# ScalarE takes each gate tile one event later in its order

## The chip, the cores and the metric

The kernel runs on the 8 cores of one Trainium2 chip, every core with the same program and its own share of the tokens. The metric is the device time of the slowest core in microseconds (us). Before the change it is 2263.07 us, the median of 3 runs (2262.09 to 2264.25).

## What is computed

Two layers of an encoder over prompt rows and over a few new rows of running streams. Layer 0 mixes with two kinds of attention, and each output is gated by silu of a projected gate. The change touches only how that gate is made.

```python
fq, fk, fv, fz, logf_p, sq, sk, sv, sz = ab_project(rmsnorm(hp, norm0_g), w_in0, b_forget)
fo = fox_prompt(fq, fk, fv, logf_p)      # softmax attention with forget terms
so = sb_prompt(sq, sk, sv)               # stick-breaking attention
mix = jnp.concatenate([fo * jax.nn.silu(fz), so * jax.nn.silu(sz)], axis=-1)
hp = hp + jnp.einsum('bsn,nd->bsd', mix, w_out0)
...
def sb_core(q, k, v, qpos, kpos):
    z = jnp.einsum('bqhd,bkhd->bhqk', q, k).astype(jnp.float32) * ATTN_SCALE
    before = kpos[None, :] < qpos[:, None]
    log_stay = jnp.where(before, jax.nn.log_sigmoid(-z), 0.0)
    after = lax.cumsum(log_stay, axis=3, reverse=True) - log_stay
    a = jnp.where(before, jnp.exp(jax.nn.log_sigmoid(z) + after), 0.0)
    return jnp.einsum('bhqk,bkhd->bqhd', a.astype(v.dtype), v)
```

Layer 1 (a projection, a spatial gating over chunks of 128 rows, an output projection) and the final norm follow; nothing there is changed.

## The kernel before

Layer 0 works through 8 groups of two heads: groups 0 to 3 are stick-breaking, 4 to 7 are forgetting attention ("fox"). Each group has 28 steps: 24 prompt steps (one block of keys against 512 queries or fewer) and 4 stream steps. Between the steps stand tiles, the projections of this group's gates and of the next group's keys, values and queries. One table, PLAN, lists the events of a group in one order, and every engine walks through it (pe_window, act_window, dve_window, pool_window, sp_window) and does its own part of each event. So each engine has a fixed program order, written out by hand, and semaphores join the engines.

The events, for step number x:

- Z x, scores. PE multiplies queries and keys (L1033, with a mask matmul L1036 where the block lies on the diagonal). In a stick-breaking group ScalarE then takes Exp of each of the two halves (L1054, act_scores_sb).
- C x, suffix sums, stick-breaking only. PE adds them to the scores (L1114 to L1121). ScalarE takes Exp of the sums, which are the weights (L1134, act_weights_sb), and then the softplus of step x+1 (L1068).
- V x, values. PE multiplies weights and values (L1153; fox L1304). VectorE works at the end of a half of 512 queries: L1173 multiplies the 512 output columns by the gates. PE's first values of the next half wait for that (semaphore s_so). Stream steps have such an end of their own (L1167; fox L1333 on VectorE, behind Ln and Exp of the row sums on ScalarE, L1317 and L1319).
- tile. PE projects into one of three banks, banks[T % 3], and waits until the tile three before it has left the bank (wait_bank). Tile kinds G and H are gates. The others are kept by VectorE (L794 to L826), and some are also copied out by ScalarE (L883).

A gate tile takes three activations on ScalarE, Exp, Ln and Exp (L861, L863, L865), which give one over one plus exp(-z) in the buffer gtmp, and then a product on VectorE (L843, or L838 for kind H), which multiplies the bank by gtmp and frees both:

```python
act.wait_ge(s_pt, T + 1)
...
act.wait_ge(s_gm, GATE_NO[T])
...
act.activation(out=gtmp[:, 0:n], in_=bk[:, 0:n], func=AF.Exp, scale=-1.0).then_inc(s_gs, 1)
...
dve.wait_ge(s_gs, 3 * GATE_NO[T] + 3)
```

VectorE already takes a gate's product late: behind its part of the next tile, or ahead of the next gate or of the next V event that ends a half or is a stream's (dve_window).

A stick-breaking group has 6 gates. In the order of PE (and of PLAN) each one stands directly ahead of a Z event:

| gate | event behind it | what follows |
|---|---|---|
| 1 | Z1 | C0, two tiles, Z2 |
| 2 | Z3 | V1, C2, a tile, Z4 |
| 3 | Z5 | V3, C4, two tiles, Z6 (stream) |
| 4 | Z8 | V6 (stream), C7, two tiles, Z9 |
| 5 | Z10 | V8 (end of a half), C9, a tile, Z11, V9 |
| 6 | Z13 (stream) | V11, C12, two tiles, Z14 |

PE may write the scores of step n only when the weights of step n-2 are made (it waits for s_a), so Z4 waits for the weights of step 2, and Z11 for those of step 9. A fox group has 10 gates, each followed in PLAN by another tile, by an event in which ScalarE has nothing to do, or, once in the whole program, by a stream's V event: gate H2 of group 7, followed by V6, then Z8, V7, Z9.

The functions that the diff touches, and what calls them:

Of the kernel before, what the change touches and what calls it, by code (L numbers as in the profile page):

```python
# [111 lines left out]
TILE = []  # L112
# [155 lines left out]
def tile_rows(i):  # L268
    return 128 if i < 16 else 64
# [24 lines left out]
def build_program():  # L294
# [41 lines left out]
    with st:  # L336
# [32 lines left out]
        def bank_bf(i):  # L369
            return banks[i][:, :].bitcast(BF16)  # L370
# [210 lines left out]
        def act_norm0(act, p):  # L581
            for k in (range(3) if p == 0 else (p + 2,)):
                if k > 16:
                    continue
                rows = tile_rows(NORM_ORDER[k])
                r = ssq[0:rows, k:k + 1]
                act.wait_ge(s_xt[k % 4], 16 * (k // 4 + 1))
                act.activation(out=junk0[0:rows, :], in_=xt[k % 4][0:rows, :], func=AF.Square,
                               accum_out=r).then_inc(s_rstd, 1)
                act.wait_ge(s_rstd, 3 * k + 1)  # L590
                act.activation(out=r, in_=r, func=AF.Ln, scale=1.0 / D, bias=1e-6).then_inc(s_rstd, 1)
                act.wait_ge(s_rstd, 3 * k + 2)
                act.activation(out=r, in_=r, func=AF.Exp, scale=-0.5).then_inc(s_rstd, 1)

        def act_forget(act, part):
            if part == 0:
                act.wait_ge(s_lga, 17)
                for j, (r0, r1, t0, t1) in enumerate(LGP):
                    v = lg[r0:r1, t0:t1, :]
                    act.activation(out=v, in_=v, func=AF.Exp, scale=-1.0).then_inc(s_lge, 1)  # L600
                    act.wait_ge(s_lge, 2 * j + 1)
                    act.activation(out=v, in_=v, func=AF.Ln, bias=1.0).then_inc(s_lge, 1)
# [247 lines left out]
        def act_tile(act, T):  # L850
            kind, g, hh, i = TILE[T]
            bk = banks[T % 3]
            if kind in "GH":
                n = 256 if kind == "H" else GCH[i][1] - GCH[i][0]
                k = 3 * GATE_NO[T]
                act.wait_ge(s_pt, T + 1)
                if k:
                    act.wait_ge(s_gm, GATE_NO[T])
                else:
                    act.wait_ge(s_Fs, 16)  # L860
                act.activation(out=gtmp[:, 0:n], in_=bk[:, 0:n], func=AF.Exp, scale=-1.0).then_inc(s_gs, 1)  # L861
                act.wait_ge(s_gs, k + 1)
                act.activation(out=gtmp[:, 0:n], in_=gtmp[:, 0:n], func=AF.Ln, bias=1.0).then_inc(s_gs, 1)  # L863
                act.wait_ge(s_gs, k + 2)
                act.activation(out=gtmp[:, 0:n], in_=gtmp[:, 0:n], func=AF.Exp, scale=-1.0).then_inc(s_gs, 1)  # L865
            elif kind == "M":
                act.wait_ge(s_pt, T + 1)
                act.activation(out=mixT[:, GROUPS[g][1] + hh, i:i + 512], in_=bank_bf(T % 3)[:, 0:512], func=AF.Copy
                               ).then_inc(s_ea, 1)
            elif T in OUT_NO:  # L870
                n = OUT_NO[T]
                rows = tile_rows(i)
                act.wait_ge(s_pt, T + 1)
                act.wait_ge(s_ed, DVE_EV[T])
                if STG_USE[n]:
                    act.wait_ge(s_stg[STG_BUF[n]], 16 * STG_USE[n])
                if i == 16:
                    for h in range(2):
                        ins = act.activation(out=stg[STG_BUF[n]][0:64, 128 * h:128 * h + 128], in_=bk[64 * h:64 * h + 64, 0:128],
                                             func=AF.Copy)  # L880
                    ins.then_inc(s_ea, 1)
                else:
                    act.activation(out=stg[STG_BUF[n]][0:rows, :], in_=bk[0:rows, 0:256], func=AF.Copy).then_inc(s_ea, 1)  # L883

                if g == 0:
                    act.wait_ge(s_ea, ACT_EV[T])
                    store_tile(act, T)

        def store_tile(eng, T):
            kind, g, hh, i = TILE[T]  # L890
            n = OUT_NO[T]
            rows = tile_rows(i)
            m, h0 = GROUPS[g]
            name = out_names[m][kind == "V"]
            dst = okv[name][i * 128:(i + 1) * 128, :] if i < 8 else okv[name + "_s"]
            eng.dma_start(out=dst[:, h0 * 128:h0 * 128 + 256], in_=stg[STG_BUF[n]][0:rows, :]).then_inc(s_stg[STG_BUF[n]], 16)
# [143 lines left out]
        def act_scores_sb(act, g, s):  # L1040
            kind, hh, base, pp = STEPS[1][s]
            n = NSTEP * g + s
            o = sb_banks(g, s)
            lo, hi, nr = (step_lo(base, pp), 512, 128) if kind == "p" else (0, 256, 64)
            parts = ((128, slice(lo, hi)), (128, slice(lo, hi))) if kind == "p" else ((128, slice(0, 256)), (64, slice(0, 32)))
            if n == 0:
                act.wait_ge(s_F2, 1)
                act.wait_ge(s_G2, 1)
                act.wait_ge(s_lfo, 32)
            for z, (rows, cs) in enumerate(parts):  # L1050
                act.wait_ge(s_z, 2 * n + z + 1)
                if n:
                    act.wait_ge(s_sp, 2 * (n - 1) + z + 1)
                act.activation(out=ubuf[z][0:rows, cs], in_=o[z][0:rows, cs], func=AF.Exp).then_inc(s_e, 1)  # L1054

        def act_softplus_sb(act, g, s):
            kind, hh, base, pp = STEPS[1][s]
            n = NSTEP * g + s
            lo = step_lo(base, pp) if kind == "p" else 0
            parts = ((128, slice(lo, 512)), (128, slice(lo, 512))) if kind == "p" else ((128, slice(0, 256)), (64, slice(0, 32)))  # L1060
            if n >= 2:
                act.wait_ge(s_c, 2 * (n - 1))
                g2, s2 = divmod(n - 2, NSTEP)
                if (g2, s2) in SUM_NO and SUM_NO[g2, s2]:
                    act.wait_ge(s_S, SUM_NO[g2, s2])
            for z, (rows, cs) in enumerate(parts):
                act.wait_ge(s_e, 2 * n + z + 1)
                act.activation(out=spb[n % 2][z][0:rows, cs], in_=ubuf[z][0:rows, cs], func=AF.Ln, bias=1.0).then_inc(s_sp, 1)  # L1068
# [240 lines left out]
        def act_values_fox(act, g, s):  # L1309
            kind, hh, base, pp = STEPS[0][s]  # L1310
            if kind == "c":
                T = STREAM_TILE[g, s]
                j = 4 * (g - NSB) + TILE[T][2]
                act.wait_ge(s_pt, T + 1)
                if j:
                    act.wait_ge(s_ed, DVE_EV[STREAM_DONE[4 * NSB + j - 1]])
                act.activation(out=rowf, in_=banks[T % 3][:, 64:96], func=AF.Ln).then_inc(f_rs, 1)  # L1317
                act.wait_ge(f_rs, 2 * j + 1)
                act.activation(out=rowf, in_=rowf, func=AF.Exp, scale=-1.0).then_inc(f_rs, 1)  # L1319
# [61 lines left out]

        def act_window(act, g):
            sb = g >= 0 and g < NSB
            for what, x in PLAN[g]:
                if what == "tile":
                    act_tile(act, x)
                elif what == "N":
                    act_norm0(act, x)
                elif what == "L":
                    act_forget(act, x)  # L1390
                elif what == "Z" and sb:
                    act_scores_sb(act, g, x)
                    if x == 0:
                        act_softplus_sb(act, g, 0)
                elif what == "Z":
                    act_scores_fox(act, g, x)
                elif what == "C":
                    act_weights_sb(act, g, x)
                    if x + 1 < NSTEP:
                        act_softplus_sb(act, g, x + 1)  # L1400
                elif what == "V" and not sb:
                    act_values_fox(act, g, x)

        def ends_or_stream(g, s):
            kind, hh, base, pp = STEPS[GROUPS[g][0]][s]
            return kind == "c" or pp == (0 if GROUPS[g][0] else 7 if base else 3)
# [746 lines left out]
        @block.scalar  # L2153
        def _(act):
            act_constants(act)
            for g in range(-1, 8):
                act_window(act, g)
            join(act, 1)
            act_out0(act)
            act_layer1(act)  # L2160
            act_out1(act)
# [118 lines left out]
```

## Time and profile before

| what | value |
|---|---|
| median of 3 runs | 2263.07 us |
| the profiled execution | 2265.41 us |
| its span on the slowest core (7) | 2263.8 us |
| spans of the 8 cores | 2249.7 to 2263.8 us |
| granted TensorE clock, mean of a core | 0.987 to 0.990 |
| PE busy | 2169.8 us, 96% |
| ScalarE (ACT) busy | 792.0 us, 35% |
| VectorE (DVE) busy | 639.1 us, 28% |
| GpSimd (POOL) busy | 438.4 us, 19% |

The profiled execution is 2.3 us above the median. In the profile PE is TensorE's matmuls and PEld its weight loads, "L861" is a line of the kernel, and a row of the timeline gives start, duration, engine, line and form; in brackets stands how long the engine sat idle before it and what it waited for. The stick-breaking groups run from about 148 to 706 us of the span, the fox groups from there to 1145 us, layer 1 after that.

### The profile page before, as it was taken

The page shows a single profiled execution, that of the slowest core. Times are in us where ns is not written, and L with a number is a line of the kernel's source. Part 1 is how long each engine was busy: PE and PEld are TensorE (multiplying, and loading weights), DVE is VectorE, ACT ScalarE, POOL GpSimd, SP SyncE. Part 2 cuts the span into 40 slices and gives each one's busy share as a digit, 9 for nine tenths or more (in the row PEclk, how much of TensorE's full clock was granted, in tenths as well). Part 3 has the DMA queues.
Part 4 walks back from the last instruction along what each step waited for, and adds up shares of the span by engine and source line. Part 5 has one row for each costly group of instructions (what it writes and reads, how often), then busy time and mean ns, then how long its engine had stood idle before and what let it go on. Part 6 is the DMA issues. An engine that isn't in the chain of part 4 may idle for free.

```text
span 2263.8 us, 51127 instructions; the slowest of 8 cores (2249.7 to 2263.8 us)
## 1 busy us (share of the span) xinstructions
PE 2169.8 (96%) x18188; PEld 1520.9 (67%) x18188; DVE 639.1 (28%) x1365; ACT 792.0 (35%) x2269; POOL 438.4 (19%) x603
## 2 busy tenths in 40 slices
PE   5799999999999999999799999999999999999998
PEld 4566766667667777778644788886666666655564
DVE  4641111111112444444524300033322212211114
ACT  4425555555554434343612355550000000001111
POOL 1013323223232111110110011142332322310000
PEclk9899999999999999999989999999999999999999
DMA  9843444435445564647984443436644545427454
GB/s 231 219 79 56 89 76 86 77 51 93 75 80 89 86 118 72 116 79 128 151 192 168 113 72 66 76 57 99 100 78 65 92 80 91 75 52 138 104 119 158
DMA packets 107390, 228.95 MB, mean 101 GB/s; under 512 B 16784, under 2 KB 42000, under 8 KB 101392
## 3 DMA queue, kind: packets, MB, share of 16 engines
q0 software_dynamic: 63936, 142.63, 40.0%
q1 hardware_dynamic: 40176, 80.66, 11.5%
q8 instruction: 161, 2.64, 0.5%
q10 hardware_dynamic: 3040, 2.39, 0.3%
q14 instruction: 77, 0.63, 0.1%
HBM read 331.48 MB, written 36.77 MB: 163 GB/s over the span
## 4 chain that ended last, share of the span: by engine, by line
PE 90%; DMA 3%; ACT 3%; issue 2%; DVE 1%; ACTq 0%; POOL 0%; DVEq 0%; SPq 0%; POOLq 0%
PE bank L1844 21%; PE bank L782 15%; PE bank L769 13%; PE bank L1780 10%; PE bank L2084 10%; PE bank L1553 5%; PE bank L1033 1%; DMA arena<-xall 1%; PE bank L1114 1%; PE bank L1153 1%; PE bank L1121 1%; PE bank L1304 1%; PE bank L1224 1%; PE bank L1119 1%; DMA o_sv<-arena 1%
## 5 line engine op out<-in xcount | busy, mean ns | idle before, releaser
L1844 PE MATMUL bank<-arena 128*128 128x368 bf16 (+1 forms) x3072 | 477.6, 317 | 0.0
L782 PE MATMUL bank<-arena 128*128 128x256 bf16 (+1 forms) x3584 | 420.6, 275 | 20.1 <-ACT arena L883 8.2
L1844 PEld LDWEIGHTS bank<-arena 128*128 128x128 bf16 x3072 | 297.9, 98 | 169.3
L782 PEld LDWEIGHTS bank<-arena 128*128 128x128 bf16 x3584 | 348.5, 98 | 78.0 <-issue 23.4
L769 PE MATMUL bank<-arena 128*128 128x368 bf16 (+3 forms) x1792 | 307.5, 326 | 1.5 <-DVE arena L838 1.5
L769 PEld LDWEIGHTS bank<-arena 128*128 128x128 bf16 x1792 | 163.8, 98 | 121.3 <-issue 3.1
L1780 PE MATMUL bank<-arena 128*128 128x256 bf16 x2048 | 227.8, 274 | 0.0
L2084 PE MATMUL bank<-arena 128*128 128x448 bf16 (+2 forms) x1280 | 222.5, 337 | 0.0
L1780 PEld LDWEIGHTS bank<-arena 128*128 128x128 bf16 x2048 | 200.3, 98 | 25.5 <-issue 0.4
L460 POOL DMA_DIRECT2D arena<-w_in x192 | 104.9, 563 | 545.2 <-PE bank L1777 296.5
L1890 ACT ACTIVATE arena<-bank 128x368 bf16<-128x368 f32 (+1 forms) x96 | 38.5, 473 | 439.9 <-PE bank L1844 439.9
L2084 PEld LDWEIGHTS bank<-arena 128*128 128x128 bf16 x1280 | 124.9, 98 | 96.4 <-issue 0.3
L1973 DVE SCALAR_TENSOR_TENSOR arena<-bank,arena 128x512 f32<-128x512 f32 x64 | 45.1, 747 | 365.2 <-PE bank L1827 365.2
L1272 ACT ACTIVATE arena<-arena 128x512 bf16<-128x512 f32 (+1 forms) x192 | 107.8, 607 | 111.7 <-DVE arena L1247 109.8
L1748 POOL TENSOR_TENSOR arena<-arena 128x1088 bf16<-128x1088 f32 x32 | 71.7, 2242 | 351.6 <-ACT arena L1890 351.6
L1054 ACT ACTIVATE arena<-bank 128x512 f32<-128x512 f32 (+3 forms) x224 | 91.5, 459 | 112.4 <-PE bank L1036 78.3
L1553 PE MATMUL bank<-arena 128*128 128x512 bf16 x512 | 113.9, 384 | 1.2 <-DVEq L490 1.2
L1134 ACT ACTIVATE arena<-bank 128x512 bf16<-128x512 f32 (+3 forms) x224 | 91.5, 466 | 45.3 <-PE bank L1121 31.2
L1247 DVE TENSOR_TENSOR arena<-bank,arena 128x512 f32<-128x512 f32 (+1 forms) x192 | 98.2, 552 | 31.5 <-PE bank L1227 17.9
L808 DVE CAST arena<-bank 128x256 bf16<-128x256 f32 x128 | 54.2, 423 | 183.1 <-PE bank L782 183.1
L1089 POOL TENSOR_TENSOR arena<-arena 128x256 f16<-128x256 f16 (+1 forms) x64 | 62.0, 968 | 225.6 <-ACT arena L1068 225.4
L1068 ACT ACTIVATE arena<-arena 128x512 f16<-128x512 f32 (+3 forms) x224 | 99.2, 503 | 0.0
(195 smaller groups left out, 2159.6 us busy)
## 6 DMA issues: line engine op xcount, KB each, us to landing
arena<-w_in POOLq DMA_DIRECT2D x320, 256.0 KB, 8.7
arena<-xall SPq DMA_DIRECT2D x24, 1024.0 KB, 9.9
arena<-w_out POOLq DMA_DIRECT2D x12, 896.0 KB, 16.4
arena<-csk POOLq DMA_DIRECT2D x16, 512.0 KB, 5.8
arena<-csv POOLq DMA_DIRECT2D x16, 512.0 KB, 5.5
arena<-cfk POOLq DMA_DIRECT2D x16, 512.0 KB, 7.1
arena<-cfv POOLq DMA_DIRECT2D x16, 512.0 KB, 9.4
arena<-w_out POOLq DMA_DIRECT2D x8, 1024.0 KB, 16.0
```

Source lines behind the costliest of these rows:

```text
L460: pool.dma_start(out=v[:, 4 * q:4 * q + 4, 0:256], in_=src[:, 1024 * q:1024 * q + 1024].rearrange("p (c n) -> p c n", c=4)).then_inc(s_sla ...
L769: ins = pe.matmul(out=bk[:, 0:c1 - c0], lhsT=w[:, c, hh * 128:(hh + 1) * 128], rhs=hT[:, c, c0:c1], start=(c == 0), stop=(c == 15))
L782: ins = pe.matmul(out=bk[0:rows, 0:264 if n == 1 else 256], lhsT=hT[:, c, t0:t0 + rows], rhs=w[:, c, :], start=(c == 0), stop=(c == 15))
L1054: act.activation(out=ubuf[z][0:rows, cs], in_=o[z][0:rows, cs], func=AF.Exp).then_inc(s_e, 1)
L1068: act.activation(out=spb[n % 2][z][0:rows, cs], in_=ubuf[z][0:rows, cs], func=AF.Ln, bias=1.0).then_inc(s_sp, 1)
L1134: act.activation(out=abuf[n % 2][z][0:rows, cs], in_=o[z][0:rows, cs], func=AF.Exp).then_inc(s_a, 1)
L1247: dve.tensor_tensor(out=ubuf[z][:, lo:512], in0=o[z][:, lo:512], in1=Frow[fox_half(g, hh, base) % 2][:, lo:512], op=ALU.subtract).then_inc ...
L1272: act.activation(out=abuf[s % 2][z][:, lo:512], in_=ubuf[z][:, lo:512], func=AF.Exp, bias=Fneg[:, kb, h0 + hh:h0 + hh + 1], scale=1.0).the ...
L1553: ins = pe.matmul(out=banks[4 + t % 4][0:rows, :], lhsT=mixT[:, hd, i * 128:i * 128 + rows], rhs=wo(hd, q), start=(hd == 0), stop=(hd == 15))
L1780: ins = pe.matmul(out=bk[0:rows, 0:256], lhsT=h1T[:, c, i * 128:i * 128 + rows], rhs=w[:, c, :], start=(c == 0), stop=(c == 15))
L1844: ins = pe.matmul(out=o, lhsT=slab[:, k, wc], rhs=h1T[:, k, t0:t1], start=(k == 0), stop=(k == 15))
L2084: ins = pe.matmul(out=banks[OUT1_BANKS[t % 8]][0:rows, 0:n], lhsT=gT_view(c)[:, i * 128:i * 128 + rows], rhs=out1_slab(j)[:, c, :], start= ...
```

## The change

act_window keeps a gate tile back by one event. When it meets a gate it remembers it; at the next event it does that event's own work first and the gate behind it, unless the next event is a tile, in which case the gate goes first. Two consecutive gates therefore keep their order. No other engine's order is touched, no instruction is added or dropped, and no wait changes what it waits for.

```diff
         def act_window(act, g):
             sb = g >= 0 and g < NSB
+            gate = None
             for what, x in PLAN[g]:
-                if what == "tile":
+                held, gate = gate, None
+                if what == "tile" and held is not None:
+                    act_tile(act, held)
+                    held = None
+                if what == "tile" and TILE[x][0] in "GH":
+                    gate = x
+                elif what == "tile":
                     act_tile(act, x)
...
                 elif what == "V" and not sb:
                     act_values_fox(act, g, x)
+                if held is not None:
+                    act_tile(act, held)
```

Of the 64 gates 25 come to stand elsewhere: the 24 of the stick-breaking groups, and one in fox group 7.

ScalarE in group 0 at gate 1, which stands ahead of Z1; L1054 is the Exp of scores, L1134 the Exp that makes the weights, L861 to L865 the gate:

```order
 L1054 ACTIVATE arena<-bank 128x128 [waits sb_scores_made]
 L1068 ACTIVATE arena<-arena 128x128 [waits sb_exp_made] x2
+L1054 ACTIVATE arena<-bank 128x256 [waits sb_scores_made,sb_softplus_made] x2
 L861 ACTIVATE arena<-bank 128x352 [waits proj_tile_made,own_F_rows_stored]
 L863 ACTIVATE arena<-arena 128x352 [waits gate_act_steps]
 L865 ACTIVATE arena<-arena 128x352 [waits gate_act_steps]
-L1054 ACTIVATE arena<-bank 128x256 [waits sb_scores_made,sb_softplus_made] x2
 L1134 ACTIVATE arena<-bank 128x128 [waits sb_suffix_summed] x2
 L1068 ACTIVATE arena<-arena 128x256 [waits sb_exp_made] x2
```

The two Exp of step 1's scores have moved ahead of the gate's three activations; the weights of step 0 stay behind both.

ScalarE in group 0 at gate 5, ahead of Z10:

```order
 L1068 ACTIVATE arena<-arena 128x128 [waits sb_exp_made]
+L1054 ACTIVATE arena<-bank 128x256 [waits sb_scores_made,sb_softplus_made] x2
 L861 ACTIVATE arena<-bank 128x368 [waits proj_tile_made,gate_made]
 L863 ACTIVATE arena<-arena 128x368 [waits gate_act_steps]
 L865 ACTIVATE arena<-arena 128x368 [waits gate_act_steps]
-L1054 ACTIVATE arena<-bank 128x256 [waits sb_scores_made,sb_softplus_made] x2
 L1134 ACTIVATE arena<-bank 128x128 [waits sb_values_added,sb_suffix_summed]
 L1134 ACTIVATE arena<-bank 128x128 [waits sb_suffix_summed]
```

The same exchange: the scores' Exp first, then the gate, then the weights of step 9.

ScalarE in fox group 7 at gate H2, ahead of the stream event V6 (L1317, L1319) and of Z8 (L1272 with 128 columns):

```order
 L1272 ACTIVATE arena<-arena 128x256 [waits fox_exponents_made]
-L861 ACTIVATE arena<-bank 128x256 [waits proj_tile_made,gate_made]
-L863 ACTIVATE arena<-arena 128x256 [waits gate_act_steps]
-L865 ACTIVATE arena<-arena 128x256 [waits gate_act_steps]
 L1317 ACTIVATE arena<-bank 128x32 [waits proj_tile_made,tile_kept_dve]
 L1319 ACTIVATE arena<-arena 128x32 [waits fox_stream_sums_act_steps]
+L861 ACTIVATE arena<-bank 128x256 [waits proj_tile_made,gate_made]
+L863 ACTIVATE arena<-arena 128x256 [waits gate_act_steps]
+L865 ACTIVATE arena<-arena 128x256 [waits gate_act_steps]
 L1272 ACTIVATE arena<-arena 128x128 [waits proj_tile_made,fox_exponents_made]
```

The gate's three activations have moved behind the two of the stream's row sums, which wait for PE's stream values.

## Rows read from the trace of the kernel before

**Rows 1.** The page's part 4, the chain that ended last, shares by engine.

```profile
PE 90%; DMA 3%; ACT 3%; issue 2%; DVE 1%; ACTq 0%; POOL 0%; DVEq 0%; SPq 0%; POOLq 0%
```

**Rows 2.** Waits of PE: line, releaser, us in total, times, longest us.

```profile
PE bank L1033 <- ACT arena L1134: 9.8, 13, 1.4
...
PE bank L1304 <- DVE arena L1354: 4.9, 2, 3.4
```

**Rows 3.** Timeline, group 0 at gate 1.

```profile
153.08 0.47 ACT L861 ACTIVATE arena<-bank 128x352 f32<-128x352 f32 x1 [4.06 <-DMA f_scr<-arena]
...
154.62 0.64 ACT L1054 ACTIVATE arena<-bank 128x256 f32<-128x256 f32 x2
...
155.15 0.45 ACT L1134 ACTIVATE arena<-bank 128x128 bf16<-128x128 f32 x2
...
155.74 0.32 PE L1033 MATMUL bank<-arena 128*128 128x384 bf16 x1 [0.69 <-ACT arena L1134]
```

**Rows 4.** Timeline, group 1 at gate 2.

```profile
303.88 0.22 PE L1036 MATMUL bank<-arena 128*128 128x128 bf16 x1
...
303.98 0.47 ACT L861 ACTIVATE arena<-bank 128x352 f32<-128x352 f32 x1 [1.48 <-PE bank L769]
...
307.50 0.59 PE L1033 MATMUL bank<-arena 128*128 128x512 bf16 x2 [0.30 <-ACT arena L1134]
```

**Rows 5.** Timeline, group 1 at gate 5.

```profile
342.84 0.22 PE L1036 MATMUL bank<-arena 128*128 128x128 bf16 x1
...
343.04 0.48 ACT L861 ACTIVATE arena<-bank 128x368 f32<-128x368 f32 x1 [1.28 <-PE bank L769]
...
344.82 0.54 DVE L843 TENSOR_TENSOR arena<-bank,arena 128x368 bf16<-128x368 f32 x1 [5.58 <-ACT arena L865]
...
345.28 0.68 DVE L1173 TENSOR_TENSOR arena<-bank,arena 128x512 bf16<-128x512 f32 x1
...
345.75 0.32 PE L1033 MATMUL bank<-arena 128*128 128x384 bf16 x1 [1.42 <-ACT arena L1134]
...
346.18 0.22 PEld L1153 LDWEIGHTS bank<-arena 128*128 128x128 bf16 x2
```

**Rows 6.** Timeline, group 1 at Z12, where ScalarE sat ready for the scores.

```profile
351.80 0.22 PE L1036 MATMUL bank<-arena 128*128 128x128 bf16 x1
...
352.17 1.09 ACT L1054 ACTIVATE arena<-bank 128x512 f32<-128x512 f32 x2 [2.58 <-PE bank L1036]
```

**Rows 7.** Timeline, group 1 behind gate 3: weights of step 4, then PE's Z6.

```profile
318.52 1.09 ACT L1134 ACTIVATE arena<-bank 128x512 bf16<-128x512 f32 x2
...
319.91 0.10 PEld L998 LDWEIGHTS bank<-arena 128*128 128x128 bf16 x1
```

**Rows 8.** Timeline, fox group 7 at gate H2.

```profile
1100.11 0.38 ACT L861 ACTIVATE arena<-bank 128x256 f32<-128x256 f32 x1 [0.22 <-PE bank L782]
...
1100.82 0.36 PE L988 MATMUL bank<-arena 128*128 128x32 bf16 x8
...
1101.10 0.42 ACT L865 ACTIVATE arena<-arena 128x256 f32<-128x256 f32 x1
...
1101.42 0.18 ACT L1317 ACTIVATE arena<-bank 128x32 f32<-128x32 f32 x1
...
1101.62 0.42 DVE L838 TENSOR_TENSOR arena<-bank,arena 128x256 bf16<-128x256 f32 x1 [1.99 <-ACT arena L865]
...
1101.69 0.23 ACT L1319 ACTIVATE arena<-arena 128x32 f32<-128x32 f32 x1
...
1102.56 0.49 DVE L1247 TENSOR_TENSOR arena<-bank,arena 128x128 f32<-128x128 f32 x2
...
1103.00 0.38 PE L1224 MATMUL bank<-arena 128*128 128x512 bf16 x1 [1.09 <-DVE arena L1247]
```

**Rows 9.** Windows in group 7: busy us of PE, PEld, DVE, ACT, POOL, granted clock, DMA.

```profile
1109.30:1112.00 2.70, 2.66 (x24) 2.56 (x25) 1.47 (x4) 1.74 (x4) 0.00 (x0) 0.50 1.00 155
1103.00:1106.00 3.00, 2.89 (x24) 2.05 (x24) 1.34 (x3) 2.19 (x5) 0.09 (x1) 1.00 0.97 128
```

## The prediction

> **What bounds the kernel.** I began with the chain that ended last [rows 1]: PE is 90% of it, ScalarE 3% and VectorE 1%. So moved activations cost or bring time only where PE then waits longer or shorter for ScalarE or VectorE. The list of PE's waits [rows 2] shows how little of that there is. In the stick-breaking groups the scores (L1033) wait for the weights (L1134) 13 times, 9.8 us in all. The timeline puts nine of the 13 just behind a gate: once behind gate 1 of group 0, four times behind gate 2, four times behind gate 5. The other four stand far from any gate. Then I read the timeline at each place where the order of instructions moved, and asked three things: when the gate's tile and the next scores reach ScalarE, what ScalarE does before the weights, and what VectorE has queued behind the gate's product.
>
> **What moves.** Nothing is added or removed, no DMA is issued by the moved step, and the queues of SP and POOL keep their order. 25 of 64 gates move: in the 24 stick-breaking ones "gate, scores' Exp, weights" becomes "scores' Exp, gate, weights". The same five activations stand ahead of the weights either way. What changes is the start: the gate's tile is ready first, and now ScalarE waits for the scores that PE makes behind it. And the gate's product on VectorE comes later by the whole Exp pair. Each place in turn:
>
> **Gate 2, four groups.** The gate started at 303.98. The first half's scores end with the mask matmul, 303.88 + 0.22 = 304.10 [rows 4]. From such an end to the Exp, where ScalarE sat ready, it is 352.17 - (351.80 + 0.22) = 0.15 us [rows 6]. So the Exp starts at 304.25, and the block of five runs 0.27 later than before. PE already waits here for the weights (0.30 us of idle at 307.50), so it pays in full: 4 x 0.27 = +1.08.
>
> **Gate 5, four groups.** The first scores end at 342.84 + 0.22 = 343.06, the Exp starts at 343.21, and the gate had started at 343.04: the weights come 0.17 later [rows 5]. VectorE fares worse. The gate's product L843 (344.82) stood on ScalarE's last gate activation with 5.58 us of idle before it. It now comes after the Exp pair too, which takes 155.15 - 154.62 = 0.53 for this form [rows 3]. So L843 is late by 0.17 + 0.53 = 0.70. Behind it in VectorE's order stands L1173, which ends the half of 512 queries, and PE's first values of the next half wait for that. L1173 ended at 345.28 + 0.68 = 345.96 and PE's weight load for those values came at 346.18, 0.22 later, though the scores ahead of it were issued: I read this as already waiting for L1173. Then PE is late by the larger of 0.17 and 0.70: 4 x 0.70 = +2.80. The lower end is 0.17 each, if VectorE was not yet the last to arrive; the upper is 0.87, both in a row. I take 0.70: the weights that those values need had already let Z11 start at 345.75, so L1173 is the only thing left that could hold them.
>
> **Gate 3, four groups.** The weights of step 4 ended at 318.52 + 1.09 = 319.61, and PE's stream scores Z6 loaded at 319.91 [rows 7]. They wait for these weights and for the cache, two waits as at gate 5. With the weights 0.22 later (between gates 5 and 2) and the 0.22 from end to load of gate 5, the load comes at 320.05, 0.14 later: 4 x 0.14 = +0.56. Lower end nothing, upper end the full 0.22 each.
>
> **Gates 4, 6, and 1 outside group 0.** PE waits at none of them. Two tiles stand between the gate's step and the next scores, and they cover some 0.2 us on the weights and about 1.3 us on the gate's product (that and an Exp pair of 1.09 [rows 6]), which frees the bank. I take nothing. If that cover is gone somewhere, it costs a part of the shift, 0.1 each as at gate 3, +1.1 for all eleven, which goes into the range. The softplus and POOL's sums are also late by the same 0.2 and lie under those tiles. Where PE waits for the softplus (behind gate 2) it is the same delay, already counted.
>
> **Gate 1 of group 0.** Here the gate waits for something else, the stored rows of F: ScalarE sat idle for 4.06 us until 153.08 [rows 3], while the scores of step 1 were long made. Their Exp now runs inside that idle time. The weights come 0.53 earlier, and PE had 0.69 us of idle to give back: -0.53.
>
> **Gate H2 of group 7.** Before, the gate ran at 1100.11 and the stream's Ln and Exp (L1317, L1319) behind it [rows 8]. Now they go first and must wait for PE's stream values, which end at 1100.82 + 0.36 = 1101.18. Add 0.15 to start (1101.33), 0.27 from L1317 to L1319 (1101.60), 0.23 for it less the 0.10 by which neighbours overlap (L1317 started at 1101.42, L865 ended at 1101.52): the gate starts at 1101.73. From its first start to its last end it took 1101.52 - 1100.11 = 1.41, then 0.10 to the product L838: 1103.24 instead of 1101.62, or +1.62. Queued behind L838 on VectorE are the stream's product and the exponents of Z8 (L1247, 1102.56), and PE waited for those already (1.09 us of idle, 1103.00). So PE pays +1.62, and its idle time grows to 2.7 us. The lower end is 0 (PE's own wait would have to lie elsewhere), the upper is below.
>
> After a wait of 3.43 us for L1354 (the longer of the two in rows 2) the granted clock is 0.50, the lower level of 1.2 GHz, while it was 1.00 just before [rows 9]. The Trainium skill, "TensorE: Matmul & The Clock Gate", Part 1, says that the clock is halved when the engine has been idle for a while and comes back only after sustained work, so a longer wait can cost more than itself. The trace agrees at the wait of 3.43. By that rule the sum would be larger by the rival below; by the rows at 1103 (1.09 us idle, clock 1.00) it would not.
>
> **Sum:** 1.08 + 2.80 + 0.56 - 0.53 + 1.62 = +5.53 us. The profiled execution took 2265.41, so it would take 2270.9. It lies 2.3 above the median of the runs, which goes from 2263.07 to **2268.6**. All eight cores run this program with the same waits, and the work behind the groups follows PE, so the slowest core shifts by the sum.
>
> About 0.2% (4.5 us) is what a measurement of this kernel can tell from no change. The bound is at 2267.6.
>
> **Rivals.**
>
> *Hidden on VectorE.* L1173 is not what PE's values wait for, and Z6 does not wait. Then gate 5 costs 0.17 and gate 3 nothing: 1.08 + 0.68 - 0.53 + 1.62 = +2.85, 2265.9, within 0.2%. For it: no row calls L1153 a wait. Against it: the gap of 0.22. Chance 0.20.
>
> *The clock falls in group 7.* With 2.7 us of idle instead of 1.09 the clock is at half when PE resumes at 1103. PE's busy time in the next 3 us is 2.89 [rows 9]; at half clock it is up to twice that, and the next chain runs over the gate tile made there: up to +2.9, so 2271.5. For it: the clock is at 0.50 some 6 us later. Against it: the wait is still shorter than 3.43. Chance 0.15.
>
> *ScalarE fills its idle time everywhere, and the kernel is faster.* The mechanism is that of gate 1 in group 0. The scores' Exp runs while the gate is not ready, and the weights come 0.53 earlier at all nine gates where PE waits: 9 x 0.53 = -4.8, 2258.3. It decides from the point where a gate's tile reaches ScalarE more than 0.53 behind the scores. Against it: at gates 2 and 5 ScalarE starts the gate before the scores are made [rows 4, 5]. Chance 0.03.
>
> That the change does nothing is ruled out by the order: 25 gates do move. But 39 of 40 fox gates keep their place, so nothing of its own is to be expected between 706 and 1090 us.
>
> **How the numbers follow.** The forecast has 0.62, the rivals 0.20, 0.15 and 0.03. The forecast's own range is 2267 to 2270; a tenth of its chance lies under the bound. Slower by over 0.2%: 0.57 + 0.15 = 0.72. Within: 0.05 + 0.20 = 0.25. Faster: 0.03. The range goes from just under the first rival, 2265.5, to the second with some of the uncovered gates, 2271.8.
>
> **What would show it.** Right: idle before L1033 behind gate 1 of group 0 falls from 0.69 to about 0.16; behind gate 2 it grows from 0.30 to about 0.57, behind gate 5 from 1.42 to about 1.6, with a new wait of about 0.5 of L1153 for L1173; L1224 in group 7 waits about 2.7. Wrong: no wait at L1153 (first rival), a clock of 0.5 right after 1103 (second), or weights earlier than before at gate 5 (third).

## The result and the profile after

The changed kernel took 2270.81 us, the median of five of its 7 runs (2268.66 to 2272.8), against 2264.25 for the kernel before in 7 runs. The ratio is 1.003, with a 95% interval from 1.0019 to 1.0041; that is 4.3 to 9.3 us slower, in the middle 6.8. The prediction was +5.53 and 2268.6, with a range of 2265.5 to 2271.8. The direction was right and the size was too small, and one mechanism stood with the rivals that belonged in the sum. In some executions of every kernel two or more cores ran at a lower clock for a long stretch: the medians and stretches here leave such executions and cores out (after the change those of 2349.05 and 2603.8 us), while the ratios leave out only the slowest of them, which widens their intervals.

| | before | after |
|---|---|---|
| median of runs | 2264.25 | 2270.81 |
| profiled execution | 2265.41 | 2271.89 |
| span of core 7 in it | 2263.8 | 2267.4 (2261.9 to 2270.3 on the eight) |
| first to last L1033 (stick-breaking), median core | 557.8 | 563.6 |
| last L1033 to the output projection (fox groups), median core | 440.0 | 443.3 |
| from there to the end | 1115.3 to 1118.1 | 1115.3 to 1115.7 |

The three lower rows are worked out from the start times of single lines on each core. I use them from here on, because they are sharper than the total. The first L1033 comes between 135.0 and 147.8 us on the eight cores of before, ahead of anything that the change touches, and that scatter is in every total. Inside the stick-breaking stretch the cores of before differ by 1.3 us only (557.4 to 558.7), and those of after by 0.4 (563.4 to 563.8), but for core 4 with 567.0. So the change costs 5.8 us in the stick-breaking groups and 3.3 in the fox groups, and the rest is 0.7 shorter, 8.4 in all. The mean span of a core says the same: 2265.7 us over the runs of the changed kernel, 2257.5 over 35 further runs of the kernel before, 8.2 apart. The slowest core, which sets the time, moved by 6.6 only; why it moved less than the mean is not shown.

The chain that ended last, of after, by engine. PE has the same 90% as before [rows 1]:

```profile
PE 90%; DMA 3%; ACT 2%; issue 2%; DVE 1%; POOL 0%; ACTq 0%; DVEq 0%; POOLq 0%; SPq 0%
```

PE's waits, core 7 of after: line, releaser, us in total, times, longest.

```profile
PE bank L1033 <- ACT arena L1134: 11.2, 12, 1.6
...
PE bank L1224 <- DVE arena L1247: 5.3, 5, 2.6
PE bank L1304 <- DVE arena L1354: 4.9, 2, 3.4
PE bank L1153 <- DVE arena L1173: 1.8, 4, 0.5
```

Against [rows 2] the scores' wait for the weights has one place less (gate 1 of group 0), but 1.4 us more in all. The wait of L1224 has grown to 2.6. And there is a wait that before did not have, L1153 for L1173, once in each stick-breaking group. The prediction had foretold all three, the last two with nearly these numbers. Gate 2 shows it in group 0 and group 1 (start, duration, then the idle time ahead of it):

```profile
162.38 0.59 PE L1033 MATMUL bank<-arena 128*128 128x512 bf16 x2 [0.86 <-ACT arena L1134]
...
307.57 0.59 PE L1033 MATMUL bank<-arena 128*128 128x512 bf16 x2 [0.57 <-ACT arena L1134]
```

In group 1 the wait went from 0.30 [rows 4] to 0.57, the predicted 0.27. Next, gate 5 of group 0, where the order of both queues can be read:

```profile
198.19 0.66 ACT L1054 ACTIVATE arena<-bank 128x256 f32<-128x256 f32 x2 [1.45 <-PE bank L1036]
...
199.91 0.51 ACT L865 ACTIVATE arena<-arena 128x368 f32<-128x368 f32 x1
200.32 0.43 ACT L1134 ACTIVATE arena<-bank 128x128 bf16<-128x128 f32 x2
200.52 0.54 DVE L843 TENSOR_TENSOR arena<-bank,arena 128x368 bf16<-128x368 f32 x1 [6.29 <-ACT arena L865]
...
200.90 0.32 PE L1033 MATMUL bank<-arena 128*128 128x384 bf16 x1 [1.59 <-ACT arena L1134]
...
201.05 0.69 DVE L1173 TENSOR_TENSOR arena<-bank,arena 128x512 bf16<-128x512 f32 x1
...
201.99 0.34 PE L1153 MATMUL bank<-arena 128*128 128x128 bf16 x2 [0.50 <-DVE arena L1173]
...
```

VectorE sat idle for 6.29 us for the gate's product L843 (5.58 before [rows 5], 0.71 more). L1173 is queued behind that product, and PE waits for it 0.50 us after having waited 1.59 us for the weights. What follows is what the sum did not have. Windows of core 7 of after, columns as in [rows 9]: ahead of and behind gate 5 in group 0, and the same two in group 1.

```profile
195.00:201.50 6.50, 4.90 (x40) 3.10 (x38) 0.98 (x2) 4.54 (x14) 0.41 (x1) 1.00 0.00 0
201.50:205.50 4.00, 3.51 (x41) 2.59 (x42) 1.03 (x3) 2.28 (x6) 1.62 (x3) 0.61 0.00 2
340.00:346.50 6.50, 4.91 (x40) 3.20 (x39) 0.74 (x2) 4.37 (x13) 0.41 (x1) 1.00 0.01 3
346.50:350.50 4.00, 3.58 (x50) 2.20 (x48) 1.57 (x4) 3.03 (x9) 1.70 (x3) 1.00 0.01 2
```

The granted clock stands at 1.00 up to 201.5 and then at 0.61 over four microseconds, so it was at the lower level, 1.2 GHz, for most of them. The 32 matmuls of L779 took 1.92 us there and 1.08 in before; the 16 of L769 behind them took 3.95, against 3.63. From the first L1153 behind gate 5 to the end of those 16 it is (205.12 + 3.95) - 201.99 = 7.08 us. In before it is (205.65 + 3.63) - 203.75 = 5.53. That is 1.55 us for one fall of the clock. In group 1 the same two waits stand (1.59 and 0.42) and the clock stays at 1.00. In before no core has a clock below 1.00 behind a gate 5; in after each core has one such stretch in its four groups, 8 of 32 places.

Core 4 has one more, behind gate 1 of group 0, and it is what makes its 567.0. The stored rows of F landed late there, PE waited 1.89 us, and the clock fell behind that single wait (a row of the timeline, then a window, both of core 4):

```profile
153.28 0.32 PE L1033 MATMUL bank<-arena 128*128 128x384 bf16 x1 [1.89 <-ACT arena L1134]
...
153.00:158.00 5.00, 4.72 (x29) 3.39 (x30) 0.76 (x2) 3.43 (x11) 2.26 (x4) 0.66 0.16 54
```

Last, fox group 7 at gate H2, core 7 of after:

```profile
1103.90 0.36 PE L988 MATMUL bank<-arena 128*128 128x32 bf16 x8
...
1104.41 0.20 ACT L1317 ACTIVATE arena<-bank 128x32 f32<-128x32 f32 x1 [1.44 <-PE bank L988]
...
1104.85 0.39 ACT L861 ACTIVATE arena<-bank 128x256 f32<-128x256 f32 x1
...
1106.35 0.42 DVE L838 TENSOR_TENSOR arena<-bank,arena 128x256 bf16<-128x256 f32 x1 [3.65 <-ACT arena L865]
...
1107.15 0.49 DVE L1247 TENSOR_TENSOR arena<-bank,arena 128x128 f32<-128x128 f32 x2
...
1107.59 0.58 PE L1224 MATMUL bank<-arena 128*128 128x512 bf16 x1 [2.59 <-DVE arena L1247]
```

The gate stands behind L1317, which waits 1.44 us for the stream's values, and the idle time of PE is 2.59 where it was 1.09 [rows 8]: +1.50. The clock behind it, and over the whole rest of the group:

```profile
1107.50:1112.00 4.50, 4.06 (x24) 2.68 (x24) 1.43 (x3) 2.41 (x5) 0.34 (x1) 0.68 0.54 119
1095.00:1151.00 56.00, 42.71 (x446) 30.68 (x443) 28.66 (x81) 30.98 (x73) 5.77 (x10) 0.70 0.86 143
```

In before the same 24 matmuls behind the wait ran at 1.00 [rows 9]. From that L1224 to the first matmul of the output projection it is 1103.00 to 1145.73 in before (42.73) and 1107.59 to 1151.81 in after (44.22): +1.49 on top of the wait. Between the last L1033 and an L1224 ahead of H2 (1081.69 in before, 1084.77 in after) nothing changed, 375.99 us before and 375.97 after, as expected from gates that keep their place.

### The profile page after: what moved, and what is told of

The parts are those of the page before. It is cut to its first block, busy times and chain, and to the rows that moved or that the text cites. A ratio compares the mean times of both kernels' runs of the same rounds, so it can differ in the third digit from the quotient of the medians.

```text
span 2270.3 us, 51127 instructions; the slowest of 8 cores (2261.9 to 2270.3 us)
## 1 busy us (share of the span) xinstructions
PE 2175.3 (96%) x18188; PEld 1522.5 (67%) x18188; DVE 639.6 (28%) x1365; ACT 792.5 (35%) x2269; POOL 437.7 (19%) x603
## 4 chain that ended last, share of the span: by engine, by line
PE 90%; DMA 3%; ACT 2%; issue 2%; DVE 1%; POOL 0%; ACTq 0%; DVEq 0%; POOLq 0%; SPq 0%
PE bank L1853 21%; PE bank L782 16%; PE bank L769 13%; PE bank L1789 10%; PE bank L2093 10%; PE bank L1562 5%; PE bank L1153 1%; PE bank L1033 1%; DMA o_sv<-arena 1%; PE bank L1114 1%; DMA arena<-w_in 1%; PE bank L1121 1%; PE bank L1304 1%; PE bank L1224 1%; PE bank L1119 1%
## 5 line engine op out<-in xcount | busy, mean ns | idle before, releaser
L782 PE MATMUL bank<-arena 128*128 128x256 bf16 (+1 forms) x3584 | 425.8, 277 | 18.5 <-DVE arena L628 5.1
L782 PEld LDWEIGHTS bank<-arena 128*128 128x128 bf16 x3584 | 351.3, 99 | 78.4 <-issue 21.4
L769 PE MATMUL bank<-arena 128*128 128x368 bf16 (+3 forms) x1792 | 308.3, 326 | 1.5 <-DVE arena L838 1.5
L769 PEld LDWEIGHTS bank<-arena 128*128 128x128 bf16 x1792 | 163.7, 98 | 122.5 <-issue 4.7
L1054 ACT ACTIVATE arena<-bank 128x512 f32<-128x512 f32 (+3 forms) x224 | 92.3, 460 | 160.1 <-PE bank L1036 98.4
L1272 ACT ACTIVATE arena<-arena 128x512 bf16<-128x512 f32 (+1 forms) x192 | 108.1, 607 | 110.6 <-DVE arena L1247 108.7
L1134 ACT ACTIVATE arena<-bank 128x512 bf16<-128x512 f32 (+3 forms) x224 | 91.0, 462 | 46.9 <-PE bank L1121 32.9
```

Of the source, the lines that this page charges most:

```text
L769: ins = pe.matmul(out=bk[:, 0:c1 - c0], lhsT=w[:, c, hh * 128:(hh + 1) * 128], rhs=hT[:, c, c0:c1], start=(c == 0), stop=(c == 15))
L782: ins = pe.matmul(out=bk[0:rows, 0:264 if n == 1 else 256], lhsT=hT[:, c, t0:t0 + rows], rhs=w[:, c, :], start=(c == 0), stop=(c == 15))
L1134: act.activation(out=abuf[n % 2][z][0:rows, cs], in_=o[z][0:rows, cs], func=AF.Exp).then_inc(s_a, 1)
L1272: act.activation(out=abuf[s % 2][z][:, lo:512], in_=ubuf[z][:, lo:512], func=AF.Exp, bias=Fneg[:, kb, h0 + hh:h0 + hh + 1], scale=1.0).the ...
```

## The experiments

The theory was that gate 5 costs 0.7 to 0.8 us in each group through VectorE's order, and about 1.6 us more through one fall of the clock, and that group 7 costs 1.5 of wait and as much of clock. Each kernel below is a small edit of the changed one, except the last two, which start from the kernel before. They are compared with two series of 35 runs of the kernel before, with medians of 2263.49 us (gate 5 back, gate 5 alone, the product behind L1173, group 7 back) and 2263.47 (the other four). In brackets stand the ratio and its interval.

### Gate 5 back in its old place

```diff
-                if what == "tile" and TILE[x][0] in "GH":
+                if what == "tile" and TILE[x][0] in "GH" and not (TILE[x][0] == "G" and TILE[x][2:] == (1, 1)):
                     gate = x
```

> The change, but gate 5 of the four stick-breaking groups stays where it was. Measured so far on most cores: the stick-breaking stretch (first to last score matmul, L1033) 557.9 us before, 563.5 with the change. Theory A: gate 5 costs 0.70 in each group, and its longer wait also brings one stretch at half clock, some 1.7 us per core. Then the stretch is 558.6 to 558.9 (only gates 1, 2 and 3 left), the clock is 1.00 all along, and the whole is about 2267.4. Theory B: the 1.7 us beyond the sum come from work that was thought hidden at gates 3, 4 and 6. Then the stretch is about 560.5 and the whole about 2269.

The stick-breaking stretch took 558.7 to 559.2 us on the eight cores, against 563.6. So gate 5 is worth 4.6 us in the company of the others, where the sum had 2.8. No core shows a clock below 1.00 behind gate 5. The fox stretch stayed long (443.7 to 444.8). The whole took 2267.17 (1.002, 0.9996 to 1.0044), which alone does not tell it from before.

### Gate 5 alone moved

```diff
-                if what == "tile" and TILE[x][0] in "GH":
+                if what == "tile" and TILE[x][0] in "GH" and (TILE[x][0] == "G" and TILE[x][2:] == (1, 1)):
                     gate = x
```

> The kernel before with gate 5 alone moved as the change moves it. Theory A: the stick-breaking stretch is 557.9 + 4 x 0.70 + 1.7 = 562.4 with a granted clock below 1.00 behind one of the four gates 5 on each core; fox stretch as before, 440. Theory B: 560.7 and a clock of 1.00.

This run took wait and clock apart by chance of its cores. Cores 3 and 1 had no fall in any of their four groups; two windows of core 3 across gate 5 of group 0:

```profile
195.00:205.00 10.00, 10.00 (x101) 6.23 (x101) 1.56 (x4) 5.52 (x14) 2.26 (x4) 1.00 0.03 8
205.00:215.00 10.00, 9.36 (x78) 5.59 (x79) 2.21 (x5) 5.46 (x20) 5.28 (x10) 1.00 0.92 162
```

and the same two of core 7, which had one:

```profile
195.00:205.00 10.00, 7.91 (x62) 4.86 (x62) 2.28 (x4) 6.14 (x19) 1.51 (x3) 0.93 0.00 1
205.00:215.00 10.00, 10.00 (x92) 6.25 (x88) 1.27 (x3) 5.00 (x12) 1.59 (x3) 0.90 0.04 8
```

The stretch of core 3 went from 557.7 to 560.9: +3.2. Of that 0.36 is gate 1 of group 0, which stands in its old place and waited 0.70 instead of 0.34 for its rows of F; the rest is 0.71 for each gate 5. The five cores with one fall took 562.1 to 563.2 and core 2 with two falls 564.2. But core 1 took 562.8 without a fall: its wait at gate 1 was 1.64, and PE sat idle 0.87 us once ahead of L782, which core 5 (563.2) has too. So the stretches do not price a fall. The distance from the scores that wait behind gate 5 to the next scores that wait for their weights does: it is 18.96 to 19.05 us without a fall and 20.31 to 20.65 with one, 1.3 to 1.6 us for each. The fox stretch was 439.7 to 443.6, with a mean of 441.8: although H2 stands in its old place here, three cores took as long in it as with the change. The whole took 2268.32 (1.0018, 1.0 to 1.0036).

### The gate's product behind L1173 on VectorE

This one leaves ScalarE as changed and lifts only VectorE's queue: the values' end goes ahead of the product of gate 5.

```diff
+                late = sb and what == "V" and gate is not None and TILE[gate][0] == "G" and TILE[gate][2:] == (1, 1)
-                if gate is not None and (is_gate or (what == "V" and ends_or_stream(g, x))):
+                if gate is not None and not late and (is_gate or (what == "V" and ends_or_stream(g, x))):
                     dve_gate(dve, gate)
```

> The change, and VectorE does L1173 (end of the half) ahead of gate 5's product instead of behind it. Theory A: the new wait of L1153 for L1173 (0.42 to 0.50, four times) is gone, the wait for the weights stays at 1.59: the stick-breaking stretch is shorter by 4 x 0.53 = 2.1, 561.4; if the clock falls only through both waits together it is 1.7 shorter still, 559.7. Rival: values of the next half are held by something else than L1173, and the stretch stays at 563.5.

The timeline of core 7 in group 1:

```profile
343.53 0.69 DVE L1173 TENSOR_TENSOR arena<-bank,arena 128x512 bf16<-128x512 f32 x1 [4.51 <-PE bank L1153]
...
345.31 0.54 DVE L843 TENSOR_TENSOR arena<-bank,arena 128x368 bf16<-128x368 f32 x1 [0.42 <-ACT arena L865]
...
345.69 0.32 PE L1033 MATMUL bank<-arena 128*128 128x384 bf16 x1 [1.59 <-ACT arena L1134]
...
346.12 0.28 PE L1153 MATMUL bank<-arena 128*128 128x128 bf16 x2
```

L1173 now runs before the product (343.53 and 345.31), L1153 follows the scores without a wait of its own, and the scores still wait 1.59. The stretch took 558.9 to 559.4, only 0.2 longer than with gate 5 in its old place, and no core shows a lower clock behind gate 5. Two things follow. The 0.7 of the prediction did run through L843 and L1173. And a wait of 1.59 alone never brought the lower clock in the 32 gates 5 of this run, while 1.59 with 0.42 to 0.50 close behind it did so once on each core of the changed kernel, and at 7 of 32 places in two further kernels with the same two waits (gate 5 alone, group 7 back). The whole took 2266.65 (1.0017, 0.9995 to 1.004).

### Group 7 back, and H2 alone

```diff
-                if what == "tile" and TILE[x][0] in "GH":
+                if what == "tile" and TILE[x][0] in "GH" and TILE[x][:2] != ("H", 7):
                     gate = x
```

> The change, but gate H2 of group 7 stays where it was. Fox stretch so far (last L1033 to the first matmul of the output projection): 440.0 before, 443.0 to 443.6 with the change. Theory A: the wait for L1247 is back at 1.09, and the half-clock stretches of group 7 fall back too: 440, 3.3 less than the change. Theory B: the clock in group 7 does not depend on this wait and only 1.5 comes back: 441.8.

The wait is as in before:

```profile
PE bank L1224 <- DVE arena L1247: 4.1, 5, 1.1
```

The fox stretch took 439.8 to 441.5 us on seven cores (443.6 on core 7), against 443.3 after and 440.0 before; the stick-breaking stretch stayed at 563.2 to 564.6. Core 7 kept the long fox stretch without the longer wait. The whole took 2270.14 (1.0034, 1.0011 to 1.0058). The counterpart moves H2 and nothing else:

```diff
-                if what == "tile" and TILE[x][0] in "GH":
+                if what == "tile" and TILE[x][0] in "GH" and TILE[x][:2] == ("H", 7) and x == GATE_OF[7, "H", 2]:
                     gate = x
```

> The kernel before with gate H2 of group 7 alone moved. Theory A: wait of L1224 for L1247 2.6 instead of 1.1, more half clock in group 7, fox stretch 443.0 to 444.5 instead of 440.0, stick-breaking stretch unchanged (557.9). Theory B: 441.6.

```profile
PE bank L1224 <- DVE arena L1247: 5.0, 5, 2.6
```

The wait is back at 2.6, the fox stretch is 441.5 to 444.7 with a mean of 442.7, and the stick-breaking one is that of before (557.5 to 558.6, core 0 560.6; there gate 1 of group 0, in its old place, made PE wait 1.90 us, with a fall of the clock behind it as on core 4 of the changed kernel). H2 costs 2.7 us here, between its wait alone (1.5) and wait and clock together (3.0). Over all kernels that keep H2 in its place (before, gate 5 alone, group 7 back, and the three below) the mean fox stretch is 440.1 to 441.8, and over the four that move it (the changed one, gate 5 back, the product behind L1173, H2 alone) 442.7 to 444.1: 2.4 apart on average, of which 1.5 is the wait. The whole took 2265.65 (1.0018, 0.9978 to 1.0059), which shows nothing by itself.

### Gate 1 of group 0 alone

```diff
-                if what == "tile" and TILE[x][0] in "GH":
+                if what == "tile" and TILE[x][0] in "GH" and g == 0 and TILE[x][2:] == (0, 2):
                     gate = x
```

> The kernel before with one gate moved, gate 1 of group 0, which waits for the stored rows of F. Theory A: where the stored rows come later than the scores of step 1, the weights come 0.53 earlier and PE gets back up to that: the idle time before L1033 behind this gate shrinks by up to 0.53 and the stick-breaking stretch is 557.2 to 557.9, never longer than before. Rival: the shift costs as at the other gates (0.2 to 0.3 longer).

Only cores 4 and 5 of its profiled run can be read. Their stick-breaking stretch took 557.0 and 557.2 us, 0.6 to 0.8 less than the 557.8 of before, where -0.5 was foretold, and neither waits at this gate. The whole (2264.30, 1.0011, 0.9975 to 1.0048) can't tell a gain of this size. Two cores are little, and the changed kernel says why it is not sure: on core 7 the first scores behind gate 1 came 7.97 us after the first ones of all in before and 7.32 in after (-0.65), but on core 4 the stored rows of F landed late in that execution and PE waited 1.89 us there, where it waited 0.24 in before. Such late rows are not the work of the change, as the 1.90 with H2 alone shows. ScalarE's new order gains nothing when the gate comes later still, since the weights stand behind the gate either way.

### Gates behind the weights

If ScalarE's weights are what PE waits for, the gate should stand behind them. This kernel is the one before with gates 1, 2 and 5 of the stick-breaking groups held until the weights and the softplus behind them are done:

```diff
             for what, x in PLAN[g]:
-                if what == "tile":
+                if what == "tile" and sb and TILE[x][0] == "G" and TILE[x][2:] in ((0, 2), (1, 2), (1, 1)):
+                    gate = x
+                elif what == "tile":
                     act_tile(act, x)
...
                         act_softplus_sb(act, g, x + 1)
+                    if gate is not None:
+                        act_tile(act, gate)
+                        gate = None
```

> The kernel before with gates 1, 2 and 5 of the stick-breaking groups taken by ScalarE two events later: behind the next scores' Exp, and also behind the weights and the softplus of the C event. VectorE's order unchanged, so its L1173 still stands behind gate 5's product. Theory A: the waits of L1033 for the weights at gates 2 and 5 go (0.30 and 1.42), but the gate's product and L1173 come about 2 us later than before, L1153 waits for L1173 instead, and the clock falls there: stick-breaking stretch 557.9 + 4 x (2.0 - 0.7) + 1.7 or more = about 565. Rival: the early weights win, and the stretch is 553.

Two waits of PE, core 3:

```profile
PE bank L1153 <- DVE arena L1173: 12.0, 4, 3.2
...
PE bank L1033 <- ACT arena L1134: 3.0, 8, 0.6
```

The scores' wait fell from 9.8 us [rows 2] to 3.0, and VectorE took all of it back and more: L1173 stands behind a product that is now later still, and PE waited 12.0 us for it, some 3 us in each group. Behind those four waits the clock fell every time on this core, and on the eight cores behind 29 of 32 (2.93 to 3.16 us each):

```profile
200.50:204.50 4.00, 3.56 (x44) 2.30 (x45) 1.36 (x4) 1.92 (x6) 0.87 (x1) 0.75 0.01 2
346.00:350.00 4.00, 3.88 (x44) 2.84 (x45) 0.93 (x3) 1.60 (x4) 0.62 (x1) 0.60 0.00 2
491.00:495.00 4.00, 3.94 (x45) 2.40 (x46) 0.98 (x3) 2.02 (x6) 1.10 (x2) 0.70 0.02 4
636.50:640.50 4.00, 3.97 (x45) 2.86 (x46) 0.95 (x3) 1.48 (x4) 0.87 (x1) 0.64 0.02 4
```

The stretch took 565.1 to 569.5, with a median of 567.7 against 563.6 after, and the whole 2273.49 (1.0038, 1.0011 to 1.0065).

The last kernel has both edits: the gates behind the weights on ScalarE, and gate 5's product behind L1173 on VectorE, that is the diff of the third experiment on top of this one.

> As the last one, and VectorE does L1173 ahead of gate 5's product. Theory A: the weights come 1.1 earlier at gate 5 and 0.7 earlier at gate 2, nothing waits for the gate, which has a tile's time to spare: 4 x (1.15 + 0.75) + 0.6 = 8.2 less than before, stick-breaking stretch about 549.7, the whole about 2256. Rival: the gate comes so late that its bank holds up PE (a wait of L769 or L782 for L843) and a part is lost: 553 to 557.

Core 3, the waits:

```profile
PE bank L769 <- DVE arena L843: 3.2, 4, 0.8
...
PE bank L1033 <- ACT arena L1134: 3.0, 8, 0.6
```

and the timeline of group 1 at gate 5:

```profile
334.52 0.69 DVE L1173 TENSOR_TENSOR arena<-bank,arena 128x512 bf16<-128x512 f32 x1 [4.51 <-PE bank L1153]
334.68 0.45 ACT L1134 ACTIVATE arena<-bank 128x128 bf16<-128x128 f32 x2
...
335.27 0.32 PE L1033 MATMUL bank<-arena 128*128 128x384 bf16 x1 [0.18 <-ACT arena L1134]
...
335.62 0.48 ACT L861 ACTIVATE arena<-bank 128x368 f32<-128x368 f32 x1
...
337.40 0.54 DVE L843 TENSOR_TENSOR arena<-bank,arena 128x368 bf16<-128x368 f32 x1 [1.52 <-ACT arena L865]
...
338.41 3.61 PE L769 MATMUL bank<-arena 128*128 128x512 bf16 x16 [0.81 <-DVE arena L843]
```

The wait of 1.42 us at gate 5 [rows 5] is down to 0.18. The stretch took 552.1 to 552.8 us on six cores, 5.5 less than before. It is not the whole gain hoped for, because the bank that the gate frees comes later too: L769 waits 0.8 us for L843, once in each group, 3.2 in all. The whole took 2258.02, the median of eight runs between 2257.28 and 2259.47 us, while the lowest of 35 runs of the kernel before was 2261.64 and their median 2263.47. The ratio is 0.9976, but its interval, 0.994 to 1.0012, includes no change. So the gain is shown for the stick-breaking stretch, and for the whole it is likely and not settled.

## Why the prediction was right in direction and short in size

**Gate 2: right, with one exception.** 0.27 was predicted, and in group 1 it is 0.57 - 0.30. In group 0 it is 0.86 - 0.29 = 0.57. The timeline shows the gate's second activation, L863, 0.85 us behind L861 there, where it came 0.56 behind in before; that is the 0.29 more, and why it came is open.

**Gate 5: right in mechanism and in size, without the clock.** The prediction took the larger of two delays, 0.70, through L843 and L1173, and gave as the sign of it a wait of about 0.5 at L1153. That wait is there (0.50 and three times 0.42), with +0.17 at the scores. From the gate's scores to the next waiting scores it is 18.41 us in before and 18.96 in after where the clock stays up; with 0.16 to 0.17 ahead of them that makes 0.71 to 0.72, the same as on core 3 with gate 5 alone. Moving L1173 ahead of the product takes the 0.55 away, and 0.11 more (18.30), so PE did wait a little for L1173 in before already, as the prediction had read from its 0.22. The rival in which VectorE hides the delay is refuted.

**The step that failed is "keeps the clock".** The sum priced every wait at its own length. The clock was considered in one place, behind H2, as a rival with a chance of 0.15, and in the stick-breaking groups not at all. There it cost 1.3 to 1.6 us on each core, once in four groups, and in group 7 it cost 1.49 on core 7 (up to 2.9 was the bound of the rival). On core 7 these two make up +3 us and are what the sum lacked: the stretches grew by 8.5 there, and without the clock by 5.4, where 5.53 was forecast. The argument against the rival was that 2.7 is shorter than 3.43, and that compared only with the one longer wait that the trace of before happened to have. The Trainium skill, "TensorE: Matmul & The Clock Gate", Part 1, says that the clock is halved after idleness and comes back only after sustained work. By that rule a longer wait costs more than itself; the trace agrees at 201.5 (0.61) and at 1107.5 (0.68), and does not at 346.5, where the same two waits left it at 1.00.

**H2: right.** 1.62 predicted, 1.50 measured. On core 7 half of the fox stretch's loss is this wait and the other half the clock. Over all kernels the clock's share is nearer to 0.9 us, and it scatters: cores with H2 in its old place took up to 443.6 us as well.

**Gate 3: too large, and gate 4 not quite nothing.** 0.14 each was predicted; the weight load came 0.14 later against the scores of gate 2, the matmul itself 0.06 later (12.58 against 12.52 us). I used the load's time, while PE's work follows the matmul. It is 0.3 us in the sum. Another 0.04 to 0.09 is lost in groups 0 and 1 by the second tile behind gate 4, where the sum had nothing and the range a part of 1.1. From gate 2's scores to gate 5's the four groups of core 7 lost 0.27, 0.31, 0.24 and 0.30; less the 0.16 of gate 5 that leaves 0.48 in all, near the 0.56 that stood for gate 3.

**Gate 1 of group 0: right in mechanism, but not a fixed sum.** -0.53 predicted, with 0.16 of the wait left; on core 7 it is -0.65, and PE no longer waits there. On core 4 the rows of F landed late and it was a loss of 1.65 us, with a fall of the clock on top. As the slowest core sets the time, and in this execution core 4 was both the slowest and the one with 1.89 us of wait there, this gain was not to be counted on.

**The sum.** For core 7 of the stick-breaking groups: 4 x 0.27 + 0.3 for gate 2, 4 x 0.71 for gate 5, 0.48 for gates 3 and 4, -0.65 for gate 1 and 1.55 for the clock give +5.6, as measured (557.9 to 563.5). Without the clock and the 0.3 it is 3.75, where 3.91 was predicted. Group 7 adds 1.50 and 1.49. That the measured time still lies inside the stated range is in part luck: the stretches grew by 9.1 and the mean span by 8.2, and only the slowest core moved by no more than 6.6.

**What stays open.** Why the clock falls at one gate 5 of four, and on cores 1 and 3 with gate 5 alone and core 6 with group 7 back at none; the 0.29 at L863 in group 0; and that the layer behind the groups was 0.7 us shorter after, which is about the scatter of its cores in before.

## What to carry to other kernels

Moving an instruction on one in-order queue moves the place of its consumer's input too, so ask who stands behind that consumer on the next engine: here the cost of gate 5 lay in VectorE's queue, and of all orders tried only the gates behind the weights together with a changed queue on VectorE gained more than 1 us (552.3 us for the stretch, against 567.7 with ScalarE's alone and 557.8 before). An engine that a critical one waits for should do what is waited for first and side work behind it. And a new wait of PE is priced with the clock that it may cost: its own length is the lower end, and the upper is that plus the work behind it at half speed.

## What the runs showed of the hardware

That two short waits close together can bring the lower clock was not expected. A wait of 1.59 us alone left it at 1.00 in every group and on every core of the one kernel that had it; 1.59 and then 0.42 to 0.50, with about 0.6 us of PE's work between them, brought it to the lower level at 8 of 32 places of the changed kernel and at 7 of 32 in each of two others. In the stick-breaking groups a single wait of 1.64 us left it at 1.00 too, one of 1.89 and one of 1.90 lowered it, and single waits of 2.93 to 3.16 us did at 29 of 32 places. One such fall behind gate 5 cost 1.3 to 1.6 us, more than the wait of 0.5 that tipped it.
